# Taking a layer's experts in descending order of their token counts, in a two-layer mixture-of-experts trunk

## What was changed

In both layers places 4 to 15 now hold the twelve other experts in descending order of their token counts. Layer 0 gets the computation of the order that layer 1 had (the pairwise comparison `ahead`, the sums over it, the order in `plan`), and its loads take the expert number from `plan`. Layer 1 loses the three operations that turned the descending order into the alternating one. Experts 0 to 3 stay at places 0 to 3.

```diff
--- before.py
+++ after.py
@@ -63,7 +63,6 @@
 MAX_BLOCKS = N_EXP + (2 * (SEQ + CTX) - N_EXP) // SLOTS
 BLK_COLS = MAX_BLOCKS + 3
 FIXED = 4
-MIDDLE = (N_EXP - 1 + FIXED) / 2 - 0.25
 ROUND = 1.5 * 2.0 ** 23
 
 
@@ -647,8 +646,6 @@
 
             def expert_at(l, p):
 
-                if l == 0:
-                    return p
                 return sp.value_load(plan[0:1, bass.ds(p + 2 + N_EXP, 1)], min_val=0, max_val=N_EXP - 1)
 
             def later_parts(l, p, which, ws, back=3):
@@ -1460,29 +1457,21 @@
 
                 total = ps[:, 4, w:w + N_EXP]
                 nb, base = rt[:, 12, 0:N_EXP], rt[:, 7, 0:N_EXP]
-                cum = rt[:, 11, 32:32 + N_EXP] if l == 0 else moe[0:1, 3328 + 3 * N_EXP:3328 + 4 * N_EXP]
+                cum = moe[0:1, 3328 + 3 * N_EXP:3328 + 4 * N_EXP]
 
                 def sooner(key):
 
                     return tt(ahead, key.unsqueeze(1).to_broadcast([P, N_EXP, N_EXP]), key.unsqueeze(2).to_broadcast([P, N_EXP, N_EXP]),
                               ALU.is_gt)
 
-                if l == 1:
-                    key = rt[:, 6, 0:N_EXP]
-                    step(stt(key, total, float(N_EXP), const("sort"), ALU.mult, ALU.add))
-                    step(sooner(key))
-                    step(dve.tensor_reduce(key, ahead, X_AXIS, ALU.add))
-                    step(stt(key, key, -2 * MIDDLE, key, ALU.add, ALU.mult))
-                    step(sooner(key))
+                key = rt[:, 11, 32:32 + N_EXP]
+                step(stt(key, total, float(N_EXP), const("sort"), ALU.mult, ALU.add))
+                step(sooner(key))
                 off = (SLOTS - 1) / (2 * SLOTS)
                 rounded(nb, total, off)
                 step(ts(nb, nb, -ROUND, 1.0, ALU.add, ALU.max))
-                if l == 0:
-                    step(dve.tensor_tensor_scan(cum, nb, nb, 0.0, ALU.add, ALU.max))
-                    step(tt(base, cum, nb, ALU.subtract))
-                else:
-                    step(tt(by_expert, ahead, nb.unsqueeze(1).to_broadcast([P, N_EXP, N_EXP]), ALU.mult))
-                    step(dve.tensor_reduce(base, by_expert, X_AXIS, ALU.add))
+                step(tt(by_expert, ahead, nb.unsqueeze(1).to_broadcast([P, N_EXP, N_EXP]), ALU.mult))
+                step(dve.tensor_reduce(base, by_expert, X_AXIS, ALU.add))
 
                 rank, full = ps[:, 4, 0:w], rt[:, 3, 0:w]
                 rounded(full, rank, -off)
@@ -1514,21 +1503,20 @@
                 sync(stt(slot_idx[:].rearrange("p (i s) -> p i s", i=2), tab.unsqueeze(1).to_broadcast([P, 2, BLK_COLS]), float(GROUPS),
                          slot_tab, ALU.mult, ALU.add), s_idx[l])
 
-                if l == 1:
-                    pos, order, blocks = (moe[0:1, 3328 + i * N_EXP:3328 + (i + 1) * N_EXP] for i in range(3))
-                    is_at, part_of = (t[0:1] for t in (ahead, by_expert))
-
-                    def bcast(row, axis):
-                        return row.unsqueeze(axis).to_broadcast([1, N_EXP, N_EXP])
-
-                    step(dve.tensor_reduce(pos, is_at, X_AXIS, ALU.add))
-                    step(tt(is_at, bcast(pos, 1), bcast(const("block")[0:1, 0:N_EXP], 2), ALU.is_equal))
-                    step(tt(part_of, is_at, bcast(nb[0:1], 1), ALU.mult))
-                    step(dve.tensor_reduce(blocks, part_of, X_AXIS, ALU.add))
-                    step(tt(part_of, is_at, bcast(const("block")[0:1, 0:N_EXP], 1), ALU.mult))
-                    step(dve.tensor_reduce(order, part_of, X_AXIS, ALU.add))
-                    step(dve.tensor_tensor_scan(cum, blocks, blocks, 0.0, ALU.add, ALU.max))
-                    step(dve.tensor_copy(plan[:, 2 + N_EXP:], order))
+                pos, order, blocks = (moe[0:1, 3328 + i * N_EXP:3328 + (i + 1) * N_EXP] for i in range(3))
+                is_at, part_of = (t[0:1] for t in (ahead, by_expert))
+
+                def bcast(row, axis):
+                    return row.unsqueeze(axis).to_broadcast([1, N_EXP, N_EXP])
+
+                step(dve.tensor_reduce(pos, is_at, X_AXIS, ALU.add))
+                step(tt(is_at, bcast(pos, 1), bcast(const("block")[0:1, 0:N_EXP], 2), ALU.is_equal))
+                step(tt(part_of, is_at, bcast(nb[0:1], 1), ALU.mult))
+                step(dve.tensor_reduce(blocks, part_of, X_AXIS, ALU.add))
+                step(tt(part_of, is_at, bcast(const("block")[0:1, 0:N_EXP], 1), ALU.mult))
+                step(dve.tensor_reduce(order, part_of, X_AXIS, ALU.add))
+                step(dve.tensor_tensor_scan(cum, blocks, blocks, 0.0, ALU.add, ALU.max))
+                step(dve.tensor_copy(plan[:, 2 + N_EXP:], order))
                 half_n = rt[0:1, 8, 0:1]
                 step(ts(half_n, cum[0:1, N_EXP - 1:], 0.5, 0.25, ALU.mult, ALU.add))
                 step(ts(half_n, half_n, ROUND, None, ALU.add))
```

## The computation

```python
def moe_ffn(h, router_w, router_bias, w_gate, w_up, w_down):
    scores = jax.nn.sigmoid((h @ router_w).astype(jnp.float32))
    sel = scores + router_bias
    # the best of four groups, and in it the two best experts
    ...
    gates = jnp.einsum('tk,tke->te', w, jax.nn.one_hot(exp_idx, N_EXPERTS, dtype=jnp.float32)).astype(h.dtype)
    y = jnp.zeros_like(h)
    for e in range(N_EXPERTS):
        a = jax.nn.silu(h @ w_gate[e]) * (h @ w_up[e])
        y = y + gates[:, e:e + 1] * (a @ w_down[e])
    return y
```

## The kernel as it stood

| what | value |
|---|---|
| time, median of 3 runs | 1165.8 us (1165.01 to 1168.77) |
| span of the profiled execution | 1166.4 us |
| granted TensorE clock, mean | 0.943 of full speed |
| TensorE matmuls busy | 983.8 us (84%) |
| VectorE busy | 402.4 us (34%) |
| ScalarE busy | 365.3 us (31%) |
| GpSimd busy | 218.6 us (19%) |
| expert matmuls (L1953) | 6304 records, 366.7 us busy, 79.3 us idle before them |
| of this idle time, ended by `expert_sets<-in_moe_w_up_dram` | 37.0 us |
| share of the chain in expert matmuls | 22% |
| share of the chain in DMA of w_up and w_down of experts | 10% and 3% |

### Profiler output for the unedited kernel

One profiled execution on the slowest core, in us unless ns is written; L12 is line 12 of the kernel. 1 busy time (PEld: TensorE's weight loads), 2 busy tenths in 40 slices (PEclk: granted clock), 3 DMA queues, 4 the chain that ended last, 5 costly groups with the idle time before them and its releaser, 6 DMA issues.

```text
span 1166.4 us, 24481 instructions
## 1 busy us (share of the span) xinstructions
PE 983.8 (84%) x9634; PEld 662.7 (57%) x9635; DVE 402.4 (34%) x848; ACT 365.3 (31%) x777; POOL 218.6 (19%) x329
## 2 busy tenths in 40 slices
PE   4899999988899979799898659999999768996571
PEld 1577777544555655466566447887555644664340
DVE  1533331346733522122122283122853621221113
ACT  3532222466832222122222344233751211120101
POOL 0000000000000034244344201910000132442221
PEclk9899999999999999899999879999999898998895
DMA  9766655998230759999999467224527789999983
GB/s 338 276 225 223 224 214 175 338 362 324 112 137 36 251 205 396 422 422 422 422 425 393 168 226 174 75 72 138 224 83 308 301 355 419 404 421 425 424 358 115
DMA packets 92967, 321.76 MB, mean 276 GB/s; under 512 B 21289, under 2 KB 33234, under 8 KB 80610
## 3 DMA queue, kind: packets, MB, share of 16 engines
q1 hardware_dynamic: 85026, 305.00, 67.9%
q0 software_dynamic: 7008, 12.62, 2.9%
q10 hardware_dynamic: 864, 3.15, 0.7%
HBM read 313.28 MB, written 13.99 MB: 281 GB/s over the span
## 4 chain that ended last, share of the span: by engine, by line
PE 66%; DMA 18%; DVE 6%; issue 4%; ACT 3%; SPq 1%; POOL 1%; POOLq 0%; DVEq 0%; ACTq 0%
PE ps L1953 22%; PE ps L1719 21%; DMA expert_sets<-in_moe_w_up_dram 10%; PE ps L1874 7%; PE ps L1616 5%; PE ps L1640 4%; DMA expert_sets<-in_moe_w_down_dram 3%; DMA ring<-in_ada_w_dram 2%; PE ps L1774 1%; PE ps L1801 1%; DMA ada_late<-in_ada_w_dram 1%; PE ps L1830 1%; DMA expert_rows<-moe,scatter_idx 1%; DMA val<-expert_rows 1%; PE ps L1657 1%
## 5 line engine op out<-in xcount | busy, mean ns | idle before, releaser
L1953 PE MATMUL ps<-expert_sets,moe 128*32 128x256 f32 x6304 | 366.7, 392 | 79.3 <-DMA expert_sets<-in_moe_w_up_dram 37.0
L1953 PEld LDWEIGHTS ps<-expert_sets,moe 128*32 128x32 f32 x6304 | 241.4, 113 | 203.3 <-issue 97.2
L1543 DVE STREAM_TRANSPOSE moe<-moe 128x256 f32<-128x256 f32 x70 | 45.8, 654 | 313.9 <-PE ps L1953 284.2
L1719 PE MATMUL ps<-w_high,x_high 128*128 128x512 f32 x352 | 142.0, 404 | 6.5 <-DVE x_low L490 5.1
L1719 PE MATMUL ps<-w_low,x_high 128*128 128x512 f32 x352 | 138.6, 394 | 0.0
L1719 PE MATMUL ps<-w_high,x_low 128*128 128x512 f32 x352 | 138.5, 393 | 0.0
L1092 ACT ACTIVATE moe<-ps 128x128 f32<-128x128 f32 x68 | 18.9, 278 | 318.5 <-PE ps L1953 309.4
L477 DVE TENSOR_TENSOR w_low<-ring,w_high 128x2048 fp32r<-128x2048 f32 x24 | 55.5, 2321 | 134.7 <-ACT w_high L474 134.7
L760 POOL MEMSET moe<- 128x128 f32 x2 | 0.4, 205 | 539.3 <-PE ps L1900 539.3
L784 POOL DMA_INDIRECT expert_rows<-moe,scatter_idx x74 | 76.0, 1027 | 85.6 <-POOL scatter_idx L821 41.4
L1719 PEld LDWEIGHTS ps<-w_high,x_high 128*128 128x128 f32 x352 | 66.7, 189 | 30.3 <-issue 14.7
(11 more groups left out here) (245 smaller groups left out, 1089.5 us busy)
## 6 DMA issues: line engine op xcount, KB each, us to landing
expert_sets<-in_moe_w_down_dram SPq DMA_DIRECT2D x32, 2048.0 KB
expert_sets<-in_moe_w_gate_dram SPq DMA_DIRECT2D x30, 2048.0 KB
expert_sets<-in_moe_w_up_dram SPq DMA_DIRECT2D x30, 2048.0 KB
ring<-in_ada_w_dram SPq DMA_DIRECT2D x16, 2048.0 KB, 8.1
ring<-in_diff_w_qkv_dram SPq DMA_DIRECT2D x6, 2048.0 KB, 8.7
ada_late<-in_ada_w_dram SPq DMA_DIRECT2D x6, 2048.0 KB, 12.4
ring<-in_na_w_qkv_dram SPq DMA_DIRECT2D x6, 2048.0 KB, 8.7
val<-expert_rows SPq DMA_DIRECT2D x12, 512.0 KB, 4.6
```

Of the source, the lines that this page charges most:

```text
L1543: dve.transpose(blk_inT, blk_in[b].rearrange("p (j k) -> p k j", k=KC)).then_inc(m_xt[l], 1)
L1719: mm = pe.matmul(ps[:, n % 2], x_part[:, k, tok], w_part, start=(k == 0 and i == 0), stop=(k == KC - 1 and i == 2))
L1953: mm = pe.matmul(ps[g * SLOTS:(g + 1) * SLOTS, bank, 0:n_out], lhs_T[:, k, :], weights(k, g), start=(k == 0), stop=(k == n_chunks - 1), sk ...
```

## Expected

Layer 0's expert stages were taken as bound by DMA and TensorE together, layer 1 by its loads. Terms -11 + 2.5 + 1.5 - 1 = -8, taken as -7.5 for lost overlap, gave 1158.3 us, range 1153 to 1167.

## Measured

The kernel now needs 0.83% more time.

The kernel before took 1165.0 us (median of five runs, 1164.1 to 1168.8), the changed one 1174.8 us (1169.9 to 1180.2). The ratio is 1.0083 with a 95% interval of 1.0056 to 1.0110. 1158.3 us had been forecast, with a range of 1153 to 1167. In one of the 41 runs of the kernel before that stand beside the experiments it took 1843.1 us, at a granted clock of 0.776; the ratios leave this run out.

What follows compares the result with a forecast made beforehand.

Steps and rivals of the forecast that it cites:

- The lighter last expert of layer 0: End of layer 0: with a one-block expert last, about 8 us remain behind the last up weight instead of 19, -11 us.
- The queue should nearly bridge it: Layer 0, five blocks at place 4: 8 MB still queued, good for 20 us; 2 to 3 us for the queue running dry.
- The rival that the forecast named: Queue dry at each of places 4 to 9, last weights 15 us later, 1170 us; slower by over 0.3%: chance 0.14.
- Its end stays with the same bytes: Layer 1: three operations fewer give -1 us; its end is unchanged, with one block behind the same bytes before and after.
- The plan of layer 0: Layer 0 plan: about ten more small VectorE operations of up to 0.41 us, half hidden behind gathers, cost 1.5 us.

## Afterwards

### Why the prediction was wrong

**The main cause.** Descending order puts the heaviest expert at place 4, where it holds a set of buffers for five blocks, about 25 us, while only some 20 us of loads are queued. The DMA queue runs dry, and since both layers end by waiting for their last weights, that time is not made up. In layer 1 this is the whole loss: with only layer 1 in descending order the kernel took 1170.9 us against 1166.0. With the lightest expert moved ahead of the heaviest, to place 4, and the rest still descending, it took 1168.4 against 1167.1, a difference within the interval. The intervals of these two runs overlap, and it is their traces that tell them apart: the expert work of layer 1 (from the issue of place 4's gate to the last down matmuls) took 209.7 us in the first and 202.5 in the second, and 203.8 in the kernel before. Second comes the price of making the order in layer 0: with all of its operations but the old order the kernel took 1169.6 us against 1166.0.

**The lighter last expert of layer 0, forecast -11 us: right in kind, 9.2 measured.** From the end of the wait for the last up weight to the last down matmuls 7.7 us pass instead of 16.8. The one block ran partly at the lower of the two clock levels and took 7.07 us where 5.39 is usual, at a granted clock of 0.83 between 650 and 660 us. In the kernel with layer 0 alone in descending order the block took 5.39 us and the same stretch 6.0, so the gain was 10.9.

**"The queue should nearly bridge it", 2 to 3 us for the queue running dry: the step that failed.** The forecast held that what was queued would nearly last until the five blocks of place 4 freed their buffers. I took TensorE's restart at 481.4 us as the landing of place 5's weights and counted 20 us of loads from there, up to 501. The queue was empty near 495, before the gate of place 7 came at 498.77, and again near 517. The missing DMA share sums to 6.8 us in layer 0 where I had 2.5. What it did to the last up weight is larger: counted from the first rank matmuls of layer 0 this weight landed 11.8 us later than before, and 3.4 us later when the order was made but not used, which leaves 8.3 to the order, close to the 8.7 us by which the bytes moved between 490 and 530 us fell short. The rival that the forecast named, a queue that runs dry at places 4 to 9 with the last weights 15 us later, was the real mechanism, though at places 4 and 5 alone: from 530 us on the share was back at 1.00.

**"Its end stays with the same bytes", layer 1 -1 us: wrong, +5.6 us.** The forecast let layer 1 gain 1 us from three operations fewer and took nothing for its queue. The bytes are the same, but an end that is set by the last load moves with every idle microsecond of the queue, and layer 1 has five blocks at place 4 too. I had worked this out for layer 0 and not carried it over; of all the terms this one was off by most. With layer 1 alone in descending order its last down weight landed 208.2 us after the issue of place 4's gate, before 202.3. The alternating order, with its lightest expert at place 4, had kept the queue full.

**The plan of layer 0, 1.5 us: under-sized, 3.4 to 3.5 measured.** The forecast took about ten more small operations, half of them hidden behind gathers. That counted GpSimd alone. ScalarE waits for the plan too before it frees the way for the 2 MB into the extra buffer, and the first scatter then landed with this load: 8.2 to 8.5 us in every kernel whose layer 0 does the eight operations, 6.0 to 6.3 in the three that don't. With nothing added but those operations the third block began 3.0 us later. Its timed runs (1168.3 against 1167.1) do not tell this from nothing, so what causes the 3.5 us rests on traces. The Trainium skill says in "DMA: Bandwidth & Descriptors", section "Issuing engines are not separate DMA queues", that DMAs from the sync engine and from GpSimd run on the same 16 engines and interleave; the longer scatters agree with it.

**A term that was missing: 3.3 us between the layers.** With less work behind the last weights of layer 0, the load of the first weight strip of layer 1 has nothing to hide behind. It was issued at 658.0 us instead of 647.2. The stretch from the last down matmuls of layer 0 to the gate of place 4 in layer 1 took 277.2 us before, 281.4 us with layer 0 alone in descending order and 277.6 with the same operations in index order, so it is the order that does it. With the lightest expert at place 4 in both layers the last expert had two blocks, the strip went out 5.8 us ahead of the last down matmuls (11.4 ahead in the kernel before, 0.5 in the changed one), and the stretch took 279.0, in between. That fits; the strip as the reason was still read from traces and not tried by itself.

**The sum.** In layer 0 -9.2 for the lighter end, +3.4 for making the order and +8.3 for the queue come to +2.5 us, where the stretch grew by 2.6. With 3.3 between the layers and 5.6 in layer 1 that is +11.4 us by the traces, against +9.8 in the medians. The terms are differences of single profiles, and such stretches scattered by about 2 us between profiles of the same order, so the closeness of the two totals is partly luck. Forecast had been -11 + 2.5 + 1.5 - 1 = -8.

### What to carry to other kernels

When loads go through a few sets of buffers, an order is judged by how long each item holds its set against the work queued behind it, not by its end alone: put a light item at the first place that has to free a set, and keep the heavy one behind it. In layer 1 here this cost nothing that the timed runs could resolve. Done in both layers it was no gain: the kernel took 1173.2 us against 1166.0, and layer 0 took 5.1 us longer from its rank matmuls to its last down matmuls, since its expert work began late: the slot indices came 10.9 us after the first rank matmuls instead of 7.7, and the third block 32.3 instead of 26.3. A gain at the end of a loop is worth having only as far as the next stage's first load does not wait for the same end. And before calling small operations hidden, look up every engine that waits for their result.

### What the runs showed of the hardware

- An indirect scatter that took 6.0 us when a 2 MB load had been issued 2.2 us before it took 8.4 us when the load was issued 0.4 us behind it. Starting the big load later made the small transfer slower.
- TensorE's lower clock cost nothing where loads set the pace: near the end of layer 1, at granted clocks of 0.50 to 0.84 between 1080 and 1120 us, blocks took 7.6 and 8.3 us instead of 5.4 in a run whose expert work there, 202.5 us, was as short as in any kernel. The Trainium skill describes such an alternation of waits for DMA and slow matmuls in "TensorE: Matmul & The Clock Gate", section "HAM oscillation — how this bites in real kernels", as a cost; here the waits were the cost and the clock was not.
- The kernel before spread from 1159 to 1173 us in 40 of 41 runs on the chips of the experiments, and the rank matmuls of layer 0 began anywhere from 402.5 to 406.8 us. Differences of 2 us between two profiles were therefore read from stretches inside the expert work, not from spans.
